# Attention with queries on partitions, and a recurrent branch whose channel groups overlap, in a two-layer mixture-of-experts backbone

**Profile.** One profiled execution on the slowest core, in us unless ns is written; L12 is line 12 of the kernel. 1 busy time (PEld: TensorE's weight loads), 2 busy tenths in 40 slices (PEclk: granted clock), 3 DMA queues, 4 the chain that ended last, 5 costly groups with the idle time before them and its releaser, 6 DMA issues.

```text
span 3986.3 us, 49590 instructions; the slowest of 8 cores (3944.6 to 3986.3 us)
## 1 busy us (share of the span) xinstructions
PE 2815.7 (71%) x17486; PEld 1683.0 (42%) x17486; DVE 1791.6 (45%) x4304; ACT 752.1 (19%) x1267; POOL 537.4 (13%) x658
## 2 busy tenths in 40 slices
PE   3785454758988887888953743637788888888880
PEld 2234111335655555555522311325555555555540
DVE  0229444854433433433563254765433333334465
ACT  2014353501110010111114332321111101110102
POOL 1210222011111111111013011011111111111103
PEclk9678666767898999999986866969989999999995
DMA  9540002579999999999953003559999999999962
GB/s 203 73 90 9 6 0 43 146 140 174 174 174 176 174 173 177 174 174 177 172 85 67 0 0 65 94 126 172 176 173 173 176 174 174 176 175 174 175 115 85
DMA packets 122807, 516.72 MB, mean 130 GB/s; under 512 B 14107, under 2 KB 53449, under 8 KB 73033
## 3 DMA queue, kind: packets, MB, share of 16 engines
q0 software_dynamic: 104944, 461.01, 68.8%
q1 hardware_dynamic: 17625, 52.53, 3.9%
HBM read 936.70 MB, written 21.00 MB: 240 GB/s over the span
## 4 chain that ended last, share of the span: by engine, by line
DMA 43%; PE 29%; DVE 10%; issue 7%; ACT 6%; POOL 3%; DVEq 0%; POOLq 0%; ACTq 0%; SPq 0%
DMA wslot<-moe_w 39%; PE ps L878 5%; PE ps L892 4%; PE ps L827 4%; PE ps L871 4%; PE ps L627 3%; DMA wslot<-mod_w 2%; POOL xres L1438 2%; PE ps L460 1%; PE ps L750 1%; ACT ffn_xn L442 1%; DVE ffn_xn L433 1%; DVE hit L1209 1%; PE ps L641 1%; DVE xc L1098 1%
## 5 line engine op out<-in xcount | busy, mean ns | idle before, releaser
L878 PE MATMUL ps<-xgT,wslot 128*128 128x256 bf16 x4096 | 607.3, 298 | 308.2 <-DMA wslot<-moe_w 308.2
L1288 DVE TENSOR_TENSOR hid<-silu,ps 128x256 bf16<-128x256 f32 x512 | 215.7, 421 | 1049.9 <-ACT silu L1017 1049.9
L878 PEld LDWEIGHTS ps<-xgT,wslot 128*128 128x128 bf16 x4096 | 428.2, 106 | 414.8 <-issue 335.1
L871 PE MATMUL ps<-xgT,wslot 128*128 128x256 bf16 x4096 | 597.4, 295 | 4.5 <-ACT xgT L1009 2.7
L1017 ACT ACTIVATE silu<-ps 128x256 f32<-128x256 f32 x512 | 196.7, 384 | 1873.6 <-PE ps L878 1873.6
L827 PE MATMUL ps<-yg,selT 128*128 128x512 bf16 x2048 | 503.4, 383 | 41.7 <-DVE xres L1252 20.5
L1252 DVE SCALAR_TENSOR_TENSOR xres<-xres,ps 128x512 f32<-128x512 f32 x576 | 390.7, 687 | 275.1 <-PE ps L827 274.4
L892 PE MATMUL ps<-wslot,hid 128*128 128x512 bf16 x2048 | 493.2, 386 | 18.6 <-DVE hid L1288 18.6
L269 POOL DMA_DIRECT2D wslot<-moe_w x384 | 207.2, 540 | 2042.5 <-PE ps L871 1083.3
L871 PEld LDWEIGHTS ps<-xgT,wslot 128*128 128x128 bf16 x4096 | 429.4, 106 | 99.6 <-issue 8.5
L827 PEld LDWEIGHTS ps<-yg,selT 128*128 128x128 bf16 x2048 | 190.4, 98 | 300.1 <-issue 125.6
(11 more groups left out here) (242 smaller groups left out, 2762.1 us busy)
## 6 DMA issues: line engine op xcount, KB each, us to landing
wslot<-moe_w POOLq DMA_DIRECT2D x384, 1024.0 KB, 38.5
wslot<-mod_w POOLq DMA_DIRECT2D x24, 1024.0 KB, 24.7
xst<-x_in SPq DMA_DIRECT2D x4, 2048.0 KB, 12.8
xres<-x_in SPq DMA_DIRECT2D x16, 512.0 KB, 4.0
xm_rows<-xm_tok SPq DMA_DIRECT2D x32, 256.0 KB, 2.9
y<-xres SPq DMA_DIRECT2D x16, 512.0 KB, 2.6
wslot<-w_in POOLq DMA_DIRECT2D x5, 1024.0 KB, 23.1
kv_out<-kvst SPq DMA_DIRECT2D x16, 256.0 KB, 2.0
```

What stands on the lines that cost most here:

```text
L871: mm = e.matmul(ps[b][:, 0:256], wslot(p1)[:, dc, fc * 128:(fc + 1) * 128], xgT[e_ % 2][:, dc, :], start=dc == 0, stop=dc == KC - 1)
L878: mm = e.matmul(ps[b][:, 256:512], wslot(p3)[:, dc, fc * 128:(fc + 1) * 128], xgT[e_ % 2][:, dc, :], start=dc == 0, stop=dc == KC - 1)
L1288: e.tensor_tensor(out=hid[fg % 2][:, fc, :], in0=s1[fc % 2], in1=ps[4 + fc % 2][:, 256:512], op=ALU.mult).then_inc(msem['hid'], 1)
```

**Timings so far.**

| | us |
|---|---|
| device time, median of 3 runs (lowest, highest) | 4010.67 (3987.53, 4013.63) |
| the profiled execution: its own time | 3987.89 |
| its span on the slowest core, core 7 | 3986.3 |
| spans of the 8 cores | 3944.6 to 3986.3 |
| die 0: median span, granted TensorE clock | 3959.1, 0.860 |
| die 1: median span, granted TensorE clock | 3974.0, 0.831 |
| attention: first output product to last normalizing step | 294.4 to 409.9 |
| recurrent branch: `bdm` load to first output product | 410.5 to 675.1 |
| routing of layer 0, then its first expert product | about 788, 850.3 |

**Reference program.**

```python
# attention: 4 query heads, 2 key heads, head dim 128, band of 3 blocks of 128 keys + 256 cached keys
s = [q @ k_ctx.T, q @ k_win.T + mask] * ATTN_SCALE
p = softmax(concat(s, sink))[..., :-1]          # one extra logit per head, dropped
o = p @ [v_ctx, v_win]
# recurrent branch: width 512, both directions
xc = conv4(xr) + b                               # depthwise, centred, 4 taps
r = sigmoid(xc @ wa + ba); i = sigmoid(xc @ wx + bx)          # block diagonal
a = exp(-8 * r * softplus(-lam))
h[t] = a[t] * h[t-1] + sqrt(1 - a[t]**2) * (i[t] * xc[t])
y = (h_forward + h_backward) * gelu(xg)
# then: concat(o, y) @ ab_out_w, layer norm, expert-choice mixture of 16 experts
```

**Modification.** Attention: the weights `pT` become the stationary operand and `v`, widened by a column of ones, the moving one, so that queries lie on partitions and one of the 129 columns is the sum; VectorE then adds the sink and takes the reciprocal on 128 x 2 instead of 128 x 256 elements. The result goes through two TensorE transposes (`att_c`) and a ScalarE copy (`att_turned`) to `attT`. Recurrent branch: the projection of group c+1 is issued between the gate products of group c (`lru_x`), its eviction, one tap and the bias (ScalarE, `lru_in`) and its other three taps (VectorE, `lru_conv`) stand between the gates and the squares of group c; the sum of the directions and the product with the gelu come one group later (`lru_out`). All that GpSimd did there but one clearing goes to VectorE and ScalarE. The diff, cut to what changes the order and the operations:

```diff
-        vtok = q_r.alloc('vtok', [P, NT, 256], BF16)
+        vtok = q_r.alloc('vtok', [P, NT, 2, 130], BF16)
...
-        rden = [at_r.alloc(f'rden{i}', [P, 256], F32) for i in range(2)]
+        rden = at_r.alloc('rden', [P, 2, 4], F32)
+        att_q = [at_r.alloc(f'att_q{i}', [P, 2, 128], BF16) for i in range(2)]
...
                 if itn >= 2:
                     e.wait_ge(att_m, 2 * (itn - 1))
+                if itn >= 4:
+                    e.wait_ge(att_e, itn - 3)
                 e.matmul(ps[b2][:, 0:256], kT[:, kv, nr * 128:(nr + 1) * 128], qa, start=True, stop=True).then_inc(att_s, 1)
...
-                vs = slice(kv * 128, (kv + 1) * 128)
-                vb = [vctx[:, 0, vs], vctx[:, 1, vs], vtok[:, nl, vs], vtok[:, n, vs], vtok[:, nr, vs]]
+                vb = [vctx[:, 0, kv], vctx[:, 1, kv], vtok[:, nl, kv], vtok[:, n, kv], vtok[:, nr, kv]]
                 if itn == 0:
-                    e.wait_ge(ctx_ld[2], 16)
+                    e.wait_ge(ctx_ld[2], 32)
+                    e.wait_ge(v_one, 2)
                 if itn >= 2:
                     e.wait_ge(att_n, itn - 1)
                 e.wait_ge(att_p, 4 * (itn + 1))
-                for kb in range(5):
-                    e.matmul(ps[bo][:, 0:256], vb[kb], pT[itn % 2][:, kb, :], start=kb == 0, stop=kb == 4)
-                for kb in range(5):
-                    mm = e.matmul(ps[bo][:, 256:512], onesb, pT[itn % 2][:, kb, :], start=kb == 0, stop=kb == 4)
+
+                for g in range(2):
+                    for kb in range(5):
+                        mm = e.matmul(ps[bo][:, g * 130:g * 130 + 129], pT[itn % 2][:, kb, g * 128:(g + 1) * 128], vb[kb][:, 0:129],
+                                      start=kb == 0, stop=kb == 4)
                 mm.then_inc(att_o, 1)
+
+            def att_c(itn):
+                b2 = 2 if itn % 2 == 0 else 6
+                e.wait_ge(att_n, itn + 1)
+                e.wait_ge(att_m, 2 * min(itn + 3, NIT))
+                if itn >= 2:
+                    e.wait_ge(att_e, itn - 1)
+                for g in range(2):
+                    mm = e.transpose(psb(b2)[:, 768 + g * 128:768 + (g + 1) * 128], att_q[itn % 2][:, g, :], identb)
+                mm.then_inc(att_t, 1)
 
             att_a(0)
             for itn in range(NIT):
                 if itn + 1 < NIT:
                     att_a(itn + 1)
                 att_b(itn)
+                if itn >= 1:
+                    att_c(itn - 1)
+            att_c(NIT - 1)
...
-            for c in range(4):
-                for tg in range(4):
-                    i = 4 * c + tg
-                    if i >= 2:
-                        e.wait_ge(xr_ev, i - 1)
+
+            banks = (0, 1, 6, 7)
+
+            def lru_x(c, tgs):
+                for tg in tgs:
+                    if c == 1:
+                        e.wait_ge(cv_0, tg + 1)
+                    elif c > 1:
+                        e.wait_ge(xg_ev, 4 * (c - 2) + tg + 1)
                     for kc in range(KC):
-                        mm = e.matmul(ps[tg % 2], wslot(wxr)[:, kc, c * 128:(c + 1) * 128], hT[:, kc, tg * 512:(tg + 1) * 512],
+                        mm = e.matmul(ps[banks[tg]], wslot(wxr)[:, kc, c * 128:(c + 1) * 128], hT[:, kc, tg * 512:(tg + 1) * 512],
                                       start=kc == 0, stop=kc == KC - 1)
                     mm.then_inc(xr_mm, 1)
+
+            def lru_g(c):
+                for tg in range(4):
+                    if c < 3:
+                        e.wait_ge(cv_0, 4 * (c + 1) + tg + 1)
+                    else:
+                        e.wait_ge(xg_ev, 4 * (c - 1) + tg + 1)
+                    for kc in range(KC):
+                        mm = e.matmul(ps[banks[tg]], wslot(wxg)[:, kc, c * 128:(c + 1) * 128], hT[:, kc, tg * 512:(tg + 1) * 512],
+                                      start=kc == 0, stop=kc == KC - 1)
+                    mm.then_inc(xg_mm, 1)
+
+            lru_x(0, range(4))
+            for c in range(4):
                 e.wait_ge(xcb_ok, c + 1)
                 for dr in range(2):
                     for tg in range(4):
@@ -708,17 +744,13 @@
                                 e.wait_ge(gt_ev, i - 3)
                             e.matmul(ps[2 + 2 * g + tg % 2], bdm[:, (dr * 2 + g) * 4 + c, :], xcb[:, tg * 512:(tg + 1) * 512],
                                      start=True, stop=True).then_inc(gt_mm, 1)
-                for tg in range(4):
-                    i = 4 * c + tg
-                    if i >= 2:
-                        e.wait_ge(xg_ev, i - 1)
-                    for kc in range(KC):
-                        mm = e.matmul(ps[6 + tg % 2], wslot(wxg)[:, kc, c * 128:(c + 1) * 128], hT[:, kc, tg * 512:(tg + 1) * 512],
-                                      start=kc == 0, stop=kc == KC - 1)
-                    mm.then_inc(xg_mm, 1)
...
+                        if c < 3 and tg % 2 == 1:
+                            lru_x(c + 1, (2 * dr + tg // 2,))
+                lru_g(c)
...
+            def att_turned(itn):
+                n, kv, b2 = itn // 2, itn % 2, 2 if itn % 2 == 0 else 6
+                e.wait_ge(att_t, itn + 1)
+                e.activation(out=attT[:, 2 * kv:2 * kv + 2, n * 128:(n + 1) * 128],
+                             in_=psb(b2)[:, 768:1024].rearrange("p (a b) -> p a b", b=128), func=AF.Copy).then_inc(att_e, 1)
...
+                if itn >= 2:
+                    att_turned(itn - 2)
+            att_turned(NIT - 2)
+            att_turned(NIT - 1)
...
-            for c in range(4):
+
+            def lru_in(c):
+
+                if c == 0:
+                    e.wait_ge(xr_z, 1)
+                else:
+                    e.wait_ge(cv_ok, c)
                 for tg in range(4):
                     e.wait_ge(xr_mm, 4 * c + tg + 1)
-                    if tg == 0:
-                        e.wait_ge(xr_z, c + 1)
-                    e.activation(out=xrp[:, 2 * tg:2 * tg + 2, 2:258], in_=ps[tg % 2].rearrange("p (a b) -> p a b", b=256),
+                    e.activation(out=xrp[:, 2 * tg:2 * tg + 2, 2:258], in_=ps[(0, 1, 6, 7)[tg]].rearrange("p (a b) -> p a b", b=256),
                                  func=AF.Copy).then_inc(xr_ev, 1)
+                if c > 0:
+                    e.wait_ge(r_ix, 2 * c)
+                for tg in range(4):
+                    e.activation(out=xc2[:, tg * 512:(tg + 1) * 512], in_=ps[(0, 1, 6, 7)[tg]], func=AF.Identity,
+                                 bias=vcol('convb', c), scale=vcol('convw', 8 + c)).then_inc(cv_0, 1)
+
+            def lru_xcb(c):
                 e.wait_ge(cv_ok, c + 1)
                 e.activation(out=xcb, in_=xc2, func=AF.Copy).then_inc(xcb_ok, 1)
-                if c > 0:
-                    e.wait_ge(r_scan, 2 * c)
+
+            lru_in(0)
+            lru_xcb(0)
+            for c in range(4):
                 for dr in range(2):
...
+                if c < 3:
+                    lru_in(c + 1)
                 for dr in range(2):
                     e.wait_ge(gt_ev, 16 * c + 8 * dr + 8)
...
                     e.wait_ge(r_sq, 2 * c + dr + 1)
                     e.activation(out=hs[dr], in_=hs[dr], func=AF.Sqrt, bias=1.0, scale=-1.0).then_inc(r_rt, 1)
+                if c < 3:
+                    lru_xcb(c + 1)
                 if c > 0:
                     e.wait_ge(r_out, c)
                 for tg in range(4):
                     e.wait_ge(xg_mm, 4 * c + tg + 1)
-                    e.activation(out=gel[:, tg * 512:(tg + 1) * 512], in_=ps[6 + tg % 2], func=AF.Gelu_apprx_tanh).then_inc(xg_ev, 1)
+                    e.activation(out=gel[:, tg * 512:(tg + 1) * 512], in_=ps[(0, 1, 6, 7)[tg]], func=AF.Gelu_apprx_tanh).then_inc(xg_ev, 1)
...
             def normed(itn):
-                n, kv, i2 = itn // 2, itn % 2, itn % 2
+                kv, i2 = itn % 2, itn % 2
                 bo = 3 if i2 == 0 else 7
+                o = ps[bo][:, 0:260].rearrange("p (g c) -> p g c", c=130)
                 e.wait_ge(att_o, itn + 1)
-                for g in range(2):
-                    e.tensor_scalar(out=rden[i2][:, g * 128:(g + 1) * 128], in0=ps[bo][:, 256 + g * 128:256 + (g + 1) * 128],
-                                    scalar1=esink[:, 2 * kv + g:2 * kv + g + 1], scalar2=None, op0=ALU.add).then_inc(dv.sem, dv.up())
+                e.tensor_tensor(out=rden[:, i2, 0:2].unsqueeze(2), in0=o[:, :, 128:129], in1=esink[:, 2 * kv:2 * kv + 2].unsqueeze(2), op=ALU.add).then_inc(dv.sem, dv.up())
                 e.wait_ge(dv.sem, dv.n)
-                e.reciprocal(out=rden[i2], in_=rden[i2]).then_inc(dv.sem, dv.up())
+                e.reciprocal(out=rden[:, i2, 2:4], in_=rden[:, i2, 0:2]).then_inc(dv.sem, dv.up())
                 e.wait_ge(dv.sem, dv.n)
-                e.tensor_tensor(out=attT[:, 2 * kv:2 * kv + 2, n * 128:(n + 1) * 128], in0=ps[bo][:, 0:256].rearrange("p (a b) -> p a b", b=128),
-                                in1=rden[i2].rearrange("p (a b) -> p a b", b=128), op=ALU.mult).then_inc(att_n, 1)
```

(90 more changed lines are left out.)

**After the run.** The kernel now needs 3.6% less time.

The kernel before took 3999.1 us (median of 4 runs, 3967.49 to 4013.63), the changed one 3845.13 us (3843.54 to 3846.38): ratio 0.964, 95% interval 0.9575 to 0.9705. The forecast was 3914 us, with a range from 3875 to 3950: faster, as forecast, but by 154 us and not by 97, and outside the range.

What follows compares the result with a forecast made beforehand. The prediction took TensorE to bound attention and VectorE the overlapped recurrent branch. Gains of 33 + 67 us, less 3 for fills and a load, gave 97 us; 4010.7 - 97 = 3914 us, range 3875 to 3950.

Steps and rivals of the forecast that it cites:

- almost nothing is given back behind them: Stages behind attention and recurrent branch: what these two save moves everything behind them, including the experts' stream.
- strongest way to a slower kernel: Expert stages: busier engines pull the granted clock down by a twentieth, costing 110 us, giving 4024 us; slower given 0.02.
- its start, 4010.7 us: Whole kernel: the time before the change from which the forecast subtracted its 97 us gain.
- attention's gain, 33 us: Attention: 32 iterations, each 1.05 us shorter than the old 3.57 us, give 33 us.
- the loads ahead of attention: Ahead of attention: two more fills and one more load cost 3 us, subtracted from the gain.
- 2.3 us, 2.5 with handovers: Attention iteration: TensorE now bounds, with twelve short products and transposes plus five score products; handovers included, about 2.5 us.
- 0.126 us for a short product: Attention on TensorE: each of twelve short products and transposes priced at 1.01 / 8 = 0.126 us.
- 0.8 us for five score products: Attention on TensorE: five score products an iteration take about 0.8 us, part of the 2.3 us.
- forecast 67 us: Recurrent branch: the stage falls from 265 to about 198 us once groups overlap, including GpSimd's removed passes.
- 36 us of VectorE's work and 3 of waiting: Recurrent branch group: taps, edges, eight elementwise passes and two scans, plus waiting for the root: 39 us, three times.
- 5 us on the first group and 27 on the last: Recurrent branch: first group pays some 5 us for projections between its gates; last ends 27 us behind its gates.
- VectorE is the limit: Recurrent branch: once groups overlap, VectorE bounds at 39 us a group, instead of the 62.0 us four-engine chain.

**Why the direction was right and the size wrong.**

**The main cause.** The change makes the kernel faster in two stages of layer 0 that run while the weight stream is almost idle, so that everything behind them moves forward: attention falls from 112.1 to 58.5 us, above all because the 1.75 us reciprocal of each iteration shrinks to 0.17 (the old kernel without it gained 46.8 us), and the recurrent branch from 251.5 to 180.3 us, 40.4 us by the passes taken off GpSimd and the eviction and tap that may start early, 30.8 by the overlap of the groups; 125 us together. With the recurrent part alone the branch took 180.2 us and attention 112.1 as before, and in one run at a like clock the whole kernel took about 70 us less, so the gains just add. The forecast held that almost nothing is given back behind them, and that was right: epilogue and router took 179.4 us instead of 179.6, the experts of layer 0 1836.7 instead of 1833.2. (It also called the weight stream nearly idle up to 675 us; it is so only from about 280 us on, which is where the two stages lie.) The forecast's strongest way to a slower kernel, a lower granted clock in the expert stages, did not come: on core 0 it was 0.87 over the experts of layer 0 and 0.93 over those of layer 1, before and after the change.

**What failed.** The forecast was 69 us too high, 3914 against 3845. Two terms of its sum were mis-sized: its start, 4010.7 us, by 43, and attention's gain, 33 us where 53.6 came, by 21.

**The start of the sum: 4010.7 us.** The forecast took its 97 us off the median of three runs, 3987.53 to 4013.63. The spans by core showed that one die of the profiled execution had a mean clock of 0.831 against 0.860; on two of its cores the q, k and v projections, which the change leaves alone, took 23 us more. In the five runs without such a lower clock the kernel before takes 3966 to 3971 us, median 3967.6: 43 us under the start. The other 25 us are the gain: against 3967.6 it is 122 us and not 97. Of these, 21 are attention's, 4 the branch's, 3 the loads ahead of attention that were charged and did not come, 1 the handover between the two stages, less 4 us by which the later stages came out longer. The range reached 39 us below the forecast, enough for the 25 us of gain but not for the 43 of the start: with 3967.6 in the place of 4010.7 the same sum gives 3871 us. No clocks are on record for the three runs of that median, so that a lower clock caused the 43 us is shown for the profiled execution and argued for them.

**Attention: forecast 33 us, measured 53.6.** The forecast let VectorE fall to 1.8 us an iteration and ScalarE to 1.9, and the iteration came out at 1.84 (ScalarE has no gap in it, VectorE works 1.4 of it). But the forecast put TensorE above both with 2.3 us, 2.5 with handovers, and this is the step that failed. The price of that, 0.126 us for a short product, came from eight transposes in the epilogue. The granted clock there was 0.50, the 1.2 GHz level; in attention it was 0.98, the 2.4 GHz level, as these two stretches show (before, core 7, then the changed kernel, core 0; the columns are busy time by engine, granted clock, DMA share, GB/s):

```profile
699.60:700.60 1.00, 1.00 (x9) 0.96 (x10) 1.00 (x3) 0.00 (x0) 0.00 (x0) 0.50 0.42 168
```

```profile
270.00:328.00 58.00, 46.62 (x527) 35.31 (x526) 44.93 (x154) 56.21 (x154) 0.00 (x0) 0.98 0.21 32
```

TensorE in that second stretch (start us, us, what):

```profile
300.89 0.27 PE L657 MATMUL ps<-qT,kctx 128*128 128x256 bf16 x1
301.00 0.27 PE L658 MATMUL ps<-qT,kctx 128*128 128x256 bf16 x1
...
301.63 0.27 PE L683 MATMUL ps<-vctx,pT 128*128 128x129 bf16 x2
301.74 0.33 PE L683 MATMUL ps<-vtok,pT 128*128 128x129 bf16 x3
301.91 0.28 PE L683 MATMUL ps<-vctx,pT 128*128 128x129 bf16 x2
```

The ten output products of 129 columns and the two transposes start 0.06 us apart and the scores of 256 columns 0.11 us apart: twelve times 0.06 and five times 0.11 are 1.3 us, well under 1.84. The Trainium skill, "TensorE: Matmul & The Clock Gate", Part 1, section "What you observe", gives a product of 128 columns 107 ns at the slow and 56 ns at the fast state; the 0.06 here agrees. The forecast's 0.8 us for five score products is what five products of 256 columns take on core 7 of before (0.83 us), where the granted clock was 0.81. With the measured 1.84 us the forecast's own arithmetic gives 3.57 - 1.84 = 1.73 us times 32, 55 us. TensorE is not out of the pace for all that: the transposes wait for the masks and the next masks for the scores behind the transposes, a loop of 1.83 us, as long as ScalarE's work, and no run tells which of the two binds. The wide reciprocal is what held the old loop: with it left out, and nothing else, attention took 65.3 us, then bound by TensorE's long products; the last 6.8 us come with the new layout.

**The recurrent branch: forecast 67 us, measured 71.2.** The forecast gave a group 36 us of VectorE's work and 3 of waiting, 39 us; the trace shows 39.4, of which 35.4 are work with its small gaps and 4.0 waiting. It put the 3 us at the root; there VectorE waits 1.25 us, and 2.70 us for ScalarE's tap, which the forecast did not name, so the sum came out right in part by luck. It put 5 us on the first group and 27 on the last; the last product follows the one before by 29 us. Its statement that VectorE is the limit was not confirmed alone: with the two passes of `i * xc` taken off VectorE and given back to GpSimd, a group took 41.0 us, not 35. In that run GpSimd's passes held VectorE up by 8.3 us a group; without that a group would by estimate still take about 39.4 us, since a chain of the same length runs over the second scan, the gates of the next group, `i * xc`, ScalarE's tap and the taps to the squares. What the forecast did not separate, the runs did: the old order with everything else changed gives 27.6 us when the next group's eviction has to wait for the last product as before (GpSimd's passes gone, four banks for the projection instead of two); that this eviction and ScalarE's tap may then run under the scans gives 12.8; the new order gives 30.8, of which 8 are the place of the projection between the gates.

**What to carry to other kernels.**

Before a product's duration is carried from one stage to another, read the granted clock of both stretches: eight transposes in the epilogue, at 0.50, were priced at 0.126 us each, and transposes of the same size in attention, at 0.98, start 0.06 us apart. Before a gain is taken off a measured time, read the clock of every core in it: here the start of the sum was off by more than any term. Look at the width over which a slow operation runs before looking at its engine: with the reciprocal over 256 elements a partition left out, the loop fell from 3.5 to 2.0 us. In a branch that is a chain over several engines, look for what makes the next group's first steps wait; letting them run early gave 12.8 us here without a new order, and the new order 30.8 more.

**What the runs showed of the hardware.**

- The reciprocal takes 1.75 us for 256 elements a partition and 0.17 us for 2, so (1754 - 166) / 254 = 6.25 ns an element; a float32 product of two tensors of 2,048 elements takes 2.29 us, 1.1 ns an element.
- GpSimd takes 4.5 us for the product for which VectorE takes 2.29. The Trainium skill, "GPSIMD Engine Reference", section 3.1, states 4497 and 2293 ns for the addition of that size; the trace agrees.
- An 8-element copy on VectorE, 0.14 us alone, took 4.43 us beside a GpSimd product, and a VectorE product 6.33 instead of 2.29. The Trainium skill, "SBUF — State Buffer", section "SBUF: two separate sides", says that a GpSimd operation and a VectorE one that needs the shared port pair (two inputs in SBUF beside a GpSimd operation that reads SBUF, or a two-port mode) exclude each other: the one that starts first has the pair for its whole instruction, and the other is blocked. This trace agrees, for a pass of 4.87 us.
- The records have a granted clock of 0.81 besides 0.5 and 1.0. At 0.81 the q, k and v projections took 137 us instead of 114, on two cores of a die while the other two had about 1.0.
